# Centring the first two blocks of the output weights inside the sample attention of a hybrid decoder step

## The diff under test

Two subtractions per run move. In the sample attention VectorE gets, at the end of iteration 42 of its loop, a wait for the six loads of the output rows and the centring of both blocks. In the mixer output the first two centrings go, ScalarE's wait for them goes, and the counts of `rows_centred` start at block 2.

```diff
-def attend_sample(nc, ident, cache_k, cache_v, q_in, k_t, v_tok, sel_bf, pages, bias_s, mix_hi, mix_lo, w_o, wo_raw):
+def attend_sample(nc, ident, cache_k, cache_v, q_in, k_t, v_tok, sel_bf, pages, bias_s, mix_hi, mix_lo, w_o, wo_raw,
+                  w_means):
...
                 if p >= 1 and c == 0:
                     lo(p - 1)
+                if it == total + lag:
+                    dve.wait_ge(s["wo_in"], 96)
+                    for m in range(2):
+                        r = wo_raw[:, m, :].rearrange("p (k f) -> p k f", k=KT)
+                        dve.tensor_tensor(r, r, w_means[:, :].unsqueeze(2).to_broadcast([P, KT, P]), ALU.subtract)
...
-                act.wait_ge(s["rows_centred"], m + 1)
                 if m >= 2:
+                    act.wait_ge(s["rows_centred"], m - 1)
                     act.wait_ge(s[f"raw_in{m % 2}"], 48 * (m // 2))
                     act.wait_ge(s["filled"], m - 1)
                 act.activation(w_hi[:, m % 2, :], raw[:, m % 2, :], ACT.Copy).then_inc(s["hi_made"], 1)
...
             def centre_rows(m):
-                if m >= 2:
-                    dve.wait_ge(s[f"raw_in{m % 2}"], 48 * (m // 2))
+                dve.wait_ge(s[f"raw_in{m % 2}"], 48 * (m // 2))
...
             def low(m):
                 dve.wait_ge(s["hi_made"], m + 1)
-                dve.wait_ge(s["rows_centred"], m + 1)
+                if m >= 2:
+                    dve.wait_ge(s["rows_centred"], m - 1)
...
-            centre_rows(0)
-            centre_rows(1)
             low(0)
             low(1)
...
-                                  bias_s, mix_hi, mix_lo, a["w_o"], rows)
+                                  bias_s, mix_hi, mix_lo, a["w_o"], rows, wo_means)
```

## The program it belongs to

```
x <- LN1(alpha*x + 0.5*SwiGLU_1(x))
x <- LN2(alpha*x + concat(att, gdn) @ w_o)
x <- LN3(alpha*x + 0.5*SwiGLU_2(x))
```

```
def layer_norm(x, g, b):
    xf = x.astype(jnp.float32)
    mu = jnp.mean(xf, -1, keepdims=True)
    var = jnp.mean(jnp.square(xf - mu), -1, keepdims=True)
    return ((xf - mu) * lax.rsqrt(var + LN_EPS) * g.astype(jnp.float32) + b.astype(jnp.float32)).astype(x.dtype)

def mixer_residual(x, att, gdn, w_o, g, b):
    return layer_norm(DEEP_ALPHA * x + jnp.concatenate([att, gdn], -1) @ w_o, g, b)
```

## Where the time went without the edit

| | us |
|---|---|
| median of 3 runs | 3014.75 (3014.38 to 3017.82) |
| the profiled execution, its own time | 3016.83 |
| its span, first to last instruction | 3015.1 |
| TensorE busy in the span | 2786.9 (92%) |
| VectorE busy | 1537.9 (51%) |
| ScalarE busy | 880.1 (29%) |
| GpSimd busy | 279.0 (9%) |
| mean granted clock of TensorE | 0.956 |

### One profiled run, no edit

One profiled execution on the slowest core, in us unless ns is written; L12 is line 12 of the kernel. 1 busy time (PEld: TensorE's weight loads), 2 busy tenths in 40 slices (PEclk: granted clock), 3 DMA queues, 4 the chain that ended last, 5 costly groups with the idle time before them and its releaser, 6 DMA issues. The chain is left out here.

```text
span 3015.1 us, 44482 instructions
## 1 busy us (share of the span) xinstructions
PE 2786.9 (92%) x17300; PEld 2559.6 (85%) x17300; DVE 1537.9 (51%) x2426; ACT 880.1 (29%) x1450; POOL 279.0 (9%) x503
## 2 busy tenths in 40 slices
PE   6999999999989999968798788797899999999998
PEld 6999999999988789953588655467899999999998
DVE  5333333333364688847777578555464333333336
ACT  2111111111132557722354544352231111111113
POOL 0000000000510000006000000572000000000000
PEclk9999999999979999957899899899899999999999
DMA  3111111111222122225111101585011111111111
GB/s 111 57 42 43 42 43 43 43 43 43 77 76 74 44 66 72 94 70 134 46 29 32 57 16 29 162 243 166 22 49 56 43 43 50 43 43 44 49 36 60
DMA packets 258973, 190.97 MB, mean 63 GB/s; under 512 B 55439, under 2 KB 236895, under 8 KB 258758
## 3 DMA queue, kind: packets, MB, share of 16 engines
q1 hardware_dynamic: 203750, 105.74, 12.4%
q0 software_dynamic: 24320, 70.95, 7.4%
q10 hardware_dynamic: 30688, 11.27, 1.4%
HBM read 161.67 MB, written 26.22 MB: 62 GB/s over the span
## 5 line engine op out<-in xcount | busy, mean ns | idle before, releaser
L681 DVE TENSOR_TENSOR ffn_hidden<-ffn_hidden,ffn_ps_b 128x1092 f32<-128x1092 f32 x44 | 56.9, 1292 | 382.6 <-PE ffn_ps_b L86 382.6
L510 ACT ACTIVATE ffn_hi_d<-ffn_raw_d,ffn_row_mean 128x1024 fp32r<-128x1024 f32 x40 | 46.1, 1153 | 579.2 <-DVE ffn_row_mean L615 579.2
L528 ACT ACTIVATE ffn_h_hi<-ffn_hidden 128x1092 fp32r<-128x1092 f32 x44 | 49.2, 1118 | 479.9 <-DVE ffn_hidden L681 479.9
L251 POOL DMA_DIRECT2D ffn_raw_d<-in_ffn_w_down x40 | 21.3, 533 | 1555.7 <-DVE ffn_lo_d L624 1412.4
L86 PE MATMUL ffn_ps_a<-first_x_hi,ffn_hi_g 128*128 128x364 f32 x528 | 118.1, 332 | 10.5 <-DVE ffn_lo_g L609 5.8
L86 PE MATMUL ffn_ps_a<-mixer_mix_hi,ffn_hi_g 128*128 128x364 f32 x528 | 118.0, 332 | 10.3 <-DVE mixer_mix_lo L749 8.0
L86 PE MATMUL ffn_ps_a<-mixer_mix_lo,ffn_hi_g 128*128 128x364 f32 x528 | 117.1, 330 | 0.0
L86 PE MATMUL ffn_ps_a<-first_x_lo,ffn_hi_g 128*128 128x364 f32 x528 | 117.1, 330 | 0.0
L86 PE MATMUL ffn_ps_a<-mixer_mix_hi,ffn_lo_g 128*128 128x364 f32 x528 | 116.8, 330 | 0.0
L86 PE MATMUL ffn_ps_a<-first_x_hi,ffn_lo_g 128*128 128x364 f32 x528 | 116.6, 329 | 0.0
L86 PE MATMUL ffn_ps_b<-first_x_lo,ffn_hi_u 128*128 128x364 f32 x528 | 116.2, 328 | 0.0
(11 more groups left out here) (719 smaller groups left out, 6948.4 us busy)
## 6 DMA issues: line engine op xcount, KB each, us to landing
ffn_raw_d<-in_ffn_w_down POOLq DMA_DIRECT2D x40, 512.0 KB, 3.8
first_ffn_raw_g<-in_ffn_w_gate SPq DMA_DIRECT2D x21, 512.0 KB
first_ffn_raw_u<-in_ffn_w_up SPq DMA_DIRECT2D x21, 512.0 KB, 3.9
second_ffn_raw_g<-in_ffn_w_gate SPq DMA_DIRECT2D x21, 512.0 KB
second_ffn_raw_u<-in_ffn_w_up SPq DMA_DIRECT2D x21, 512.0 KB, 3.9
scratch_qkv<-first_res POOLq DMA_DIRECT2D x12, 544.0 KB, 3.0
delta_cur<-scratch_qkv SPq DMA_DIRECT2D x8, 768.0 KB, 5.5
ats_k_raw<-in_cache_k POOLq DMA_DIRECT2D x96, 64.0 KB, 3.2
```

The lines of the kernel that those rows point to most:

```text
L251: eng.dma_start(dst, src).then_inc(raw_in[kind], 16)
L510: act.activation(d_hi[:, k, :], raw["d"][:, :], ACT.Identity, bias=row_mean[:, k:k + 1]).then_inc(whi_done["d"], 1)
L528: act.activation(h_hi[:, par, fb, :], act_buf[:, fb, :], ACT.Copy).then_inc(hhi_done, 1)
L681: dve.tensor_tensor(hid, hid, ps_b[:, :, 0:SL], ALU.mult).then_inc(mul_done, 1)
```

## On the chip

Run time stayed within half a per cent, up by 0.24%.

Eighteen runs of each kernel, compared side by side: the changed kernel takes 3018.57 us (median), the kernel before 3011.48 us. The ratio is **1.0024**, 95% interval 1.0015 to 1.0033: slower by some 7 us. The forecast of 3022.0 us was counted from the median of the three runs shown then, 3014.75, and stood 7.2 us above it. With eighteen runs the kernel before comes out 3.3 us lower, so 3018.57 lies at the lower end of the range (3018.5 to 3024.5), although the difference is the one forecast. Single runs of one kernel differ by up to 15 us (before: 3003.93 to 3017.82, changed: 3013.63 to 3028.36), so the ratio needs its interval. A second comparison later, on another occasion, gave 1.0009 (1.0000 to 1.0018); the two intervals meet at 1.0015 to 1.0018.

A forecast was written before the change was run, and what follows sets the result against it. TensorE, busy 92%, was taken to bound the kernel, losing time only where it stands still, as at the seam. Median 3014.75 + 5.8 (seam 5.6, residual 0.2, head 0) + about 1.5 for the clock gave 3022.0 us, range 3018.5 to 3024.5.

The forecast's parts named there:

- Where the wait stands and what it holds back: End of attention on VectorE: some 5 us idle until the rows land, with last norm, scaling and low part queued behind.
- The mixer output opens 5.6 us later: Seam between attention and mixer output: opening 5.6 us after that of before, ends 4.9 and 5.8 us.
- a wait under 4 us: Sign of being wrong: VectorE's idle time ahead of the moved centrings under 4 us, where some 5 us was forecast.
- the same mechanism, but only 5 us: Rival at the seam: wait costs 4.9 to 5.3 us, clock falls no more often, 3019.7 to 3020.7 us; 13%.
- The head gains nothing at block 2: Mixer output: the 1.3 to 1.6 us gained at its head are worth 0, since block 2 hangs on the residual.
- the earlier start counts after all: Rival at block 2: residual does not hold it, the 1.5 us come back, no gap grows, 3018.9 us; 14%.
- The earlier weight loads delay the residual by 0.2 us: Mixer output: loads of blocks 2 and 3, 1.3 to 1.6 us earlier, delay residual and block 2 by 0.2 (0 to 0.5).
- The clock: TensorE behind block 2's gap: low stretch mostly follows; 0 added to a run that pays already, at most 1.7 us.
- GpSimd's descriptors held back by VectorE: Rival at the residual's loads: without centrings beside them they land up to 1.2 us sooner, 3020.8 or 3019.4 us; 5%.
- The sum: Whole kernel: 5.6 + 0.2 + 0 on the profiled run; from the median 5.8 + about 1.5, to 3022.0 us.

The follow-up runs named there:

- after_again: The changed kernel itself, profiled and compared a second time on another occasion; 1.0009 of the kernel before.
- early: Changed kernel, with SyncE issuing the output rows' six loads among its cache loads in iterations 28 and 31 of 42; 1.0006 of the kernel before.
- wait_only: Changed kernel with the wait for the six loads kept on VectorE but the two centrings left out altogether; 1.0007 of the kernel before.
- hold: Changed kernel, with SyncE's loads of weight blocks 2 and 3 held back until the whole residual has landed; 1.0004 of the kernel before.
- each_after: Changed kernel with one semaphore for each of the residual's eight rows, so ScalarE scales each as it lands; 0.9995 of the kernel before.
- no_head: Kernel before without the two centrings at the head of the mixer output and ScalarE's wait for them; 0.9996 of the kernel before.
- each: Kernel before with one semaphore for each of the residual's eight rows, so ScalarE scales each row as it lands; 0.9986 of the kernel before.
- each_no_head: Kernel before with the edits of no_head and each together; 0.9985 of the kernel before.
- late: Changed kernel, but VectorE waits for the output rows and centres them behind its last low part, not ahead of its last norm; 1.0002 of the kernel before.

## Afterwards

### Why the prediction was right or wrong

*Where the wait stands and what it holds back*: right. A DMA releases VectorE; centrings, norm, scaling and low part follow, with no wait but the low part's own for ScalarE's high part (1.05 us; 0.90 before); 6.65 us from landing to opening in the changed kernel and 6.7 in after_again. With early the cost is gone, with wait_only 3.1 us of it stay.

*"The mixer output opens 5.6 us later"*: this is the term that was mis-sized, and that the first comparison met the forecast difference (7.1 us for 7.2) is in part luck. It measured 5.1 and 3.8 us, the second under the stated lower end of 4.9, and 5.6 (hold) and 2.4 (each_after) in its relatives. I took SyncE's wait for the rows as the last arrival of before, from one execution. From the marks the cost is 6.65 us behind the landing less what was due anyway, which is the smaller of 5.5 us and 2.7 us plus the time from values to landing. That time was 3.3 us in the profile that I had, and -0.3 to 3.6 us over the twelve profiles with the late loads. Put into the rule they give 2.4 to 5.5 us, mean 4.3. In nine of the twelve the landing of a cache page released the last value matmuls, and the 32 of them took 1.97 us at a granted clock of 1.00 (hold) and 3.68 us at 0.50 (no_head): both move the values' end. One of the signs that I had named for being wrong, a wait under 4 us, did show in the first profile: 3.81 us where I had some 5 (5.16 in after_again). The wait's own length is no measure of the cost, though: it also depends on when the last copy ends, and of the two profiles the one with the shorter wait has the larger cost. Of my rivals, "the same mechanism, but only 5 us" is nearer to the mean than the forecast.

*The head gains nothing at block 2*: right, by no_head, each and each_no_head. The rival that the earlier start counts after all is refuted for this kernel, and true for one whose residual is not late.

*The earlier weight loads delay the residual by 0.2 us*: not contradicted, and not shown. Block 2 came 34.40 and 33.97 us after the opening, where 33.7 to 34.0 was forecast. The two profiles of the changed kernel have the residual 0.2 and 0.6 us later than the two of before, the means of all kernels differ by 0.2 us, and the ranges overlap, as each shows. What hold shows is that the loads as a whole cost the residual about 2 us (15.51 us without them, 17.24 and 17.67 with them).

*The clock*: the low stretch behind block 2 followed in both profiles of the changed kernel (6.1 us of matmuls, and 3.4 us) and in one of the two of the kernel before; it never did where the gap was gone. Of six profiles with 3.31 us or more of idle time ahead of block 2, one (late) had none; hold, with 2.63 us, had none either. Part 1 of "TensorE: Matmul & The Clock Gate" of the Trainium skill says that activity lifts the slow level and idling brings it back; these runs agree in direction, with 5 of 6 against none of the five without a gap. But my use of the low stretch to explain the 2.1 us between the profiled execution and the median was not borne out: runs of one kernel differ by 14 us, and no run here ties that to this gap.

*GpSimd's descriptors held back by VectorE*: not seen. ScalarE had the first residual row 4.32 us after the opening with the centrings beside the loads (each) and 4.08 to 4.23 us without them. "SBUF — State Buffer" of the Trainium skill says, in its section on the two separate sides, that some VectorE operations keep GpSimd from writing descriptors; at most 0.24 us could be laid to that here.

*The sum*: 4.3 us at the seam on average, 0.2 us of residual and up to 1.6 us of clock (2.8 us lost for 1.2 in the first pair of profiles) make 4.5 to 6.1 us, 0.15 to 0.20%, an estimate from these rows. That lies between the two measurements (0.24% and 0.09%), in the lower part of the first's interval and at the upper end of the second's. What stays open is how much of the difference between the two comparisons is the changing distance from values to landing and how much is plain scatter; a repeat of the kernel before against itself gave 1.0008.

### What to carry to other kernels

Work moved into an idle slot brings its inputs' arrival with it: ask when its data land, and what is queued behind the wait on that engine, before counting the slot as free. Time saved at the head of a stage counts only if the next engine that waits does not wait for something else; here one wait for all eight rows of the residual hid everything, and waiting row by row was worth more than the whole edit. A seam where several arrivals race should be read from more than one execution, since the last to arrive may be another each time.

### What was not expected of the hardware

Loads of 0.4 MB on SyncE's queue, with 9% of the DMA engines' time in the trace, delayed the 4.4 MB of the residual on GpSimd's queue by 1.7 to 2.2 us on top of 15.5 (the two profiles of the changed kernel against the one of hold). SyncE's queue in the changed kernel, from the opening to the residual's landing (packets, MB, share of 16 engines):

```profile
q1 hardware_dynamic: 882, 0.44, 9.2%
```

Over the twelve profiles with the late loads the landing of the output rows, issued behind the last value pages, moved against the end of the last value matmuls by nearly 4 us, from 0.3 us ahead of it to 3.6 us behind it.
